# Mixture-of-experts stage of a two-layer trunk: experts' blocks in four even runs, weight gathers that skip a resident expert, outputs written by slot and gathered per token

## The chip, the core and the metric

The kernel runs on one core of a Trainium2 chip, in fp32. A core has TensorE (PE in the profile; its weight loads are PEld), VectorE (DVE), ScalarE (ACT), GpSimd (POOL) and SyncE (SP), and 16 DMA engines that all queues share. The metric is the device time of one launch in microseconds (us), as the median of three runs.

## The reference

A trunk of two layers over 256 context and 512 latent tokens of width 1024: attention and then a mixture of experts in layer 0, a diagonal state-space scan (S5) and then a mixture of experts in layer 1. The change is in the mixture of experts, which sees T = 768 tokens in layer 0 and 512 in layer 1:

```python
_, eidx = lax.top_k(jnp.where(emask, biased, -jnp.inf), TOP_K)     # 8 of 64 experts per token
gates = jnp.take_along_axis(scores, eidx, axis=1)
gates = gates / jnp.sum(gates, axis=-1, keepdims=True) * ROUTED_SCALE
...
def expert_block(args):
    xb, e = args
    return swiglu(xb, w_gate[e], w_up[e], w_down[e])               # 1024 -> 256 -> 1024
...
y = out[dest] * sw[:, None].astype(out.dtype)
routed = jax.ops.segment_sum(y, stok, num_segments=T)
return routed + swiglu(tok, sh_gate, sh_up, sh_down)
```

How many tokens an expert gets is data. With the inputs as drawn, the reference's routing gives in layer 0 counts from 391 down to 22, which are 129 blocks of up to 64 tokens, and in layer 1 counts from 252 down to 7, which are 95 blocks. The three weight matrices of an expert are 3.15 MB.

## The kernel before

A *body* of the expert loop works on four blocks of 64 tokens, in two *units* (`u`) of two blocks (`h`): 128 rows gathered into `XG[u]`, transposed on TensorE into `XT[u]`, gate and up products (32 matmuls of 64 x 128 by 512 columns, L772), silu and product, transposes of `HH[u]`, and the down products (16 matmuls, L757) of the *other* unit, whose output goes to `OS`. Slots 0 to 3 of the weight ring hold one expert each: slot 2u+h serves block h of unit u.

**What sets the order.** The experts are ranked by their counts and taken in 16 *quads* of four. A quad has as many bodies as its largest expert needs blocks, at least one. With the counts above that is 7+3+3+3+8*2+4*1 = 36 bodies in layer 0 and 4+3+4*2+10*1 = 25 in layer 1. SP loads the next quad's four gate/up pairs when the quad's last gate/up products are done (L446 ff.), and its four down matrices after the last down products: 12 DMAs of 1 MB at every change of quad, none between.

**POOL's part.** Per unit it gathers the 128 token rows from the scratch `f` by the indices `idxg` (L1774), and scatters the unit's output, already multiplied by its gates, with an add into one of two accumulators in DRAM (`acc`, L1779). The indices come from one-hot matmuls (`pick`, `slots`) that also carry the gates; rows that belong to no token go to a trash row. The accumulators are first filled with zeros by SP.

**After the loop.** SP waits until all scatters have landed, then loads four parts of 512 KB per 128-token tile; DVE adds them (L1482 to L1484), ACT takes the norm, DVE scales and adds to the residual `X` (L1489, L1490). Behind layer 0, DVE then waits for four rows of modulation and computes the S5 input for six tiles (L1683, L1684), and only then does S5 start. Behind layer 1 the result is stored.

**Elsewhere.** Between 242 and 538 us, beside attention, POOL computes S5's tables (L1846 ff.) in the buffer that `X` otherwise takes. SP loads their inputs, stores the results, and then loads `X` again (L633), which the residual after attention needs (L1756).

## Time and profile before

| | us |
|---|---|
| median of three runs (3170.01 to 3197.12) | 3184.56 |
| the profiled execution, its own time | 3177.77 |
| its span in the trace | 3176.0 |
| expert loop of layer 0, first gate/up matmul to last output | 795.2 to 1757.2 |
| expert loop of layer 1 | 2358.3 to 3127.0 |

All times below are microseconds from the start of the span. In a table by stages each line gives a stretch, its length, the busy time of each engine with its number of instructions, the TensorE clock granted (1.00 is 2.4 GHz), the mean busy share of the DMA engines and the bytes they moved per time. In a timeline each line has start, duration, engine, source line, operation, output<-input, and in brackets the idle time before it with what ended it; SPq is a DMA issued by SP. In a table of groups a line gives count, total busy time, mean duration of one in ns, and the idle time before the group.

### The profile page before, as it was taken

To read this page: it belongs to the slowest core of one execution; us is meant where nothing else is said; L and a number is where in the kernel's file an instruction comes from. 1 tells how busy PE (TensorE), PEld (TensorE's weight loads), DVE (VectorE), ACT (ScalarE), POOL (GpSimd) and SP (SyncE) were. 2 spreads that over 40 slices of the span, in tenths; PEclk is the share of its full clock that TensorE was granted. 3 is DMA by queue.
4 is the path that set the end of the run, shared out by engine and by line. 5 is a ranking of instruction groups with operands and counts; after the bars stand their busy time and mean duration, and the time that the engine had idled before them with its cause. 6 is when DMAs were issued, how large, how long until landed. Compare 5 with 4: busy or idle time off the path is not lost.

```text
span 3176.0 us, 37426 instructions
## 1 busy us (share of the span) xinstructions
PE 2486.1 (78%) x11709; PEld 1134.4 (36%) x11710; DVE 1078.7 (34%) x3031; ACT 568.9 (18%) x932; POOL 603.1 (19%) x554
## 2 busy tenths in 40 slices
PE   4578999999999999999986046279679999766663
PEld 0144444454343333333332036264433333322221
DVE  4233333233333333333322528811423333211114
ACT  1021222221111111111111234010211111111111
POOL 0008897000122112222111000000002222111110
PEclk8789999989999999999988558689799999988886
DMA  9953223136447779999999655361466799999997
GB/s 337 395 179 105 86 91 109 44 139 266 111 111 246 258 254 333 322 323 338 304 371 369 230 186 169 87 192 50 159 242 179 252 313 346 349 370 374 359 366 263
DMA packets 208221, 760.35 MB, mean 239 GB/s; under 512 B 50607, under 2 KB 63535, under 8 KB 155311
## 3 DMA queue, kind: packets, MB, share of 16 engines
q1 hardware_dynamic: 172316, 629.48, 51.8%
q0 software_dynamic: 35840, 130.04, 16.9%
q8 instruction: 37, 0.61, 0.1%
q14 instruction: 28, 0.22, 0.0%
HBM read 629.98 MB, written 125.27 MB: 238 GB/s over the span
## 4 chain that ended last, share of the span: by engine, by line
PE 56%; DMA 26%; DVE 10%; issue 4%; SPq 3%; ACT 1%; DVEq 0%; POOLq 0%; ACTq 0%
PE ps L772 17%; DMA sb_rows<-scratch_f,sb_idxg 11%; PE ps L757 8%; DMA sb_ring<-w_up 7%; PE ps L234 6%; DMA sb_ring<-ada_w 4%; PE ps L893 4%; PE ps L1045 3%; PE ps L723 2%; PE ps L977 2%; PE ps L934 2%; PE ps L1015 2%; PE ps L1014 2%; PE ps L1020 1%; DMA sb_ring<-scratch_acc 1%
## 5 line engine op out<-in xcount | busy, mean ns | idle before, releaser
L772 PE MATMUL ps<-sb_ring,sb_work 128*64 128x512 f32 x3904 | 890.9, 610 | 165.1 <-DMA sb_ring<-w_up 159.8
L772 PEld LDWEIGHTS ps<-sb_ring,sb_work 128*64 128x64 f32 x3904 | 293.8, 141 | 742.6 <-issue 741.5
L757 PE MATMUL ps<-sb_ring,sb_work 128*64 128x512 f32 x1952 | 452.1, 605 | 4.0 <-issue 2.8
L1774 POOL DMA_INDIRECT sb_rows<-scratch_f,sb_idxg x126 | 123.1, 977 | 1270.2 <-DVE sb_gateg L1414 1233.1
L1453 DVE TENSOR_TENSOR sb_work<-sb_work,ps 128x256 f32<-128x256 f32 x122 | 51.4, 421 | 822.4 <-ACT sb_work L1121 822.4
L1779 POOL DMA_INDIRECT scratch_acc<-sb_work,sb_idxs x122 | 202.4, 1659 | 170.1 <-DVE sb_work L1440 157.1
L1121 ACT ACTIVATE sb_work<-ps 128x256 f32<-128x256 f32 x122 | 46.9, 384 | 953.8 <-PE ps L772 953.8
L757 PEld LDWEIGHTS ps<-sb_ring,sb_work 128*64 128x64 f32 x1952 | 131.2, 138 | 234.3 <-issue 220.2
L234 PE MATMUL ps<-sb_ident,sb_rows 128*128 128x128 f32 x992 | 145.2, 290 | 65.1 <-DMA sb_rows<-scratch_f,sb_idxg 62.8
L1787 POOL TENSOR_TENSOR sb_work<-sb_work,sb_rows 128x256 f32<-128x256 f32 x10 | 7.4, 742 | 817.7 <-ACT sb_rows L1087 817.7
L1123 ACT ACTIVATE sb_work<-ps 128x1024 f32<-128x1024 f32 x122 | 125.0, 1024 | 163.8 <-PE ps L234 163.8
L1422 DVE SCALAR_TENSOR_TENSOR sb_work<-sb_iota_b,sb_work 128x384 bf16<-128x384 bf16 (+1 forms) x252 | 131.0, 561 | 54.2 <-issue 54.2
L1115 ACT ACTIVATE sb_work<-ps,sb_gates 128x512 f32<-128x512 f32 x122 | 83.8, 687 | 357.3 <-PE ps L757 357.3
L234 PEld LDWEIGHTS ps<-sb_ident,sb_rows 128*128 128x128 f32 x992 | 122.3, 195 | 70.2 <-DMA sb_rows<-scratch_f,sb_idxg 66.8
L234 PE MATMUL ps<-sb_ident,sb_work 128*128 128x128 f32 x392 | 83.6, 323 | 57.8 <-DVE sb_work L1684 53.7
L909 PE MATMUL ps<-sb_ring,sb_csl 128*32 128x512 f32 x384 | 62.6, 784 | 80.3 <-DMA sb_ring<-ada_w 80.2
L893 PE MATMUL ps<-sb_ring,sb_work 128*128 128x512 f32 x256 | 112.0, 600 | 11.5 <-DMA sb_ring<-w_glu 11.5
L1846 POOL TENSOR_TENSOR sb_x<-sb_x 128x512 f32<-128x512 f32 (+1 forms) x48 | 56.5, 1177 | 254.2 <-DMA sb_x<-s_b 250.6
L812 PE MATMUL ps<-sb_ident,sb_ring 96*128 96x96 f32 x64 | 13.8, 374 | 115.7 <-ACT sb_ring L1153 115.5
L1455 DVE COPY sb_work<-ps 128x256 f32<-128x256 f32 x122 | 51.8, 425 | 141.8 <-PE ps L234 141.8
L1440 DVE TENSOR_SCALAR sb_work<-ps,sb_gates 128x512 f32<-128x512 f32 x122 | 91.5, 750 | 1.8
L234 PEld LDWEIGHTS ps<-sb_ident,sb_work 128*128 128x128 f32 x392 | 64.8, 207 | 67.4 <-issue 42.4
(345 smaller groups left out, 2814.0 us busy)
## 6 DMA issues: line engine op xcount, KB each, us to landing
sb_ring<-w_gate SPq DMA_DIRECT2D x128, 1024.0 KB, 9.5
sb_ring<-w_up SPq DMA_DIRECT2D x128, 1024.0 KB, 13.7
sb_ring<-w_down SPq DMA_DIRECT2D x128, 1024.0 KB, 9.7
sb_ring<-ada_w SPq DMA_DIRECT2D x24, 2048.0 KB, 14.2
sb_x<-scratch_cc SPq DMA_DIRECT2D x16, 1152.0 KB, 5.3
sb_ring<-scratch_acc SPq DMA_DIRECT2D x30, 512.0 KB, 11.7
sb_rows<-scratch_mod SPq DMA_DIRECT2D x18, 512.0 KB, 9.9
scratch_w<-sb_x SPq DMA_DIRECT2D x32, 256.0 KB, 2.0
```

The lines of the kernel that those rows point to most:

```text
L234: ins = nc.tensor.transpose(dst[:, j * P:j * P + src.shape[0]], src[:, j::n], ident[0:src.shape[0], 0:src.shape[0]])
L723: mm = nc.tensor.matmul(PS[:, 4 + n % 2, :], HT[:, j, n * P:(n + 1) * P], gu_rhs(3, j), start=j == 0, stop=j == DC - 1)
L757: mm = nc.tensor.matmul(PS[h * HB:(h + 1) * HB, 4 + half, :], HHT[u][:, j, h * HB:(h + 1) * HB], dn_rhs(2 * u + h, j, half), start=j == 0, ...
L772: mm = nc.tensor.matmul(PS[h * HB:(h + 1) * HB, 2 + u, :], XT[u][:, j, h * HB:(h + 1) * HB], gu_rhs(2 * u + h, j), start=j == 0, stop=j == ...
L893: mm = nc.tensor.matmul(PS[:, 4 + 2 * (n % 2) + w, :], YT[:, j, m * P:(m + 1) * P], WG[h][:, j, w, :], start=j == 0, stop=j == DC - 1)
L1045: mm = nc.tensor.matmul(PS[:, 2 * (t % 2) + half, :], OT[:, h, t * P:(t + 1) * P], w_o[:, h, half * 512:(half + 1) * 512], start=h == 0, s ...
L1115: act.activation(OS[u][:, 0:512], PS[:, 4, :], ACT.Copy, scale=gates[:, u:u + 1]).then_inc(S(f"out_a{l}"), 1)
L1123: act.activation(XT[1 - u], bank2(0).rearrange("p (j n) -> p j n", j=DC), ACT.Copy).then_inc(S(f"xt_ready{l}"), 1)
L1422: ins = v.scalar_tensor_tensor(OH[k][:, N, h * HB:(h + 1) * HB], places, SHIFT[:, bass.ds(i, 1)], wanted, ALU.add, ALU.is_equal)
L1440: v.tensor_scalar(OS[u][:, 512:1024], PS[:, 5, :], gates[:, u:u + 1], None, ALU.mult).then_inc(S(f"out_v{l}"), 1)
L1774: pool.indirect_dma_start(out=dst, out_offset=None, in_=f_d[l][:, :], in_offset=bass.IndirectOffsetOnAxis(ap=idxg[:, u:u + 1], axis=0)).th ...
L1779: pool.indirect_dma_start(out=acc_d[l][u][:, :], out_offset=bass.IndirectOffsetOnAxis(ap=idxs[:, u:u + 1], axis=0), in_=src, in_offset=Non ...
```

## The change

Blocks of 64 tokens are numbered through in the order of the experts. With B = ceil(blocks/4) bodies, slot s takes blocks s*B to (s+1)*B-1. By the counts above B is 33 in layer 0 and 24 in layer 1. Each slot walks through its own run of experts, and a table `words` gives the expert of slot s in body i. The matrices of the first body are loaded by SP. For every later body POOL issues, per unit, four gathers of gate and up (indices `widg`) and two of down (`widd`), 128 rows of 8 KB each; where the slot's expert stays the same, 2^20 is added to the indices, which puts them out of bounds, and the rows are skipped. How many of the four slots take a new expert from one body to the next (a slot behind the last block counts as none):

| slots that change | 0 | 1 | 2 | 3 | 4 | transitions | experts loaded |
|---|---|---|---|---|---|---|---|
| layer 0 | 1 | 7 | 19 | 4 | 1 | 32 | 61 |
| layer 1 | 0 | 1 | 8 | 10 | 4 | 23 | 63 |

The outputs, no longer scaled, are written by POOL to their slots in a scratch `o` (two writes of 64 rows per unit). After the loop POOL gathers, per tile, the eight rows of every token (eight gathers of 128 rows); DVE multiplies three of them by their gates and adds, TensorE does the other five with diagonal matrices (`DIAG`), and the shared expert's output is loaded from `so`. The residual and, in layer 0, the S5 input follow tile by tile in one loop, with the modulation rows loaded ahead. Accumulators, zero fills, the trash row, the ranking of experts and the gates in `pick` are gone. Slots of `o` that may stay unwritten are filled once with finite values: 34 DMAs of 1 MB, issued by SP among the DMAs for S5's tables. As their source is a part of V, SP now waits for V before it loads the first table inputs.

```diff
@@ SP, mixture of experts
-            with sp.Fori(1, QUADS) as quad:
-                end = sp.value_load(units[0:1, bass.ds(quad - 1, 1)], min_val=1, max_val=P)
...
-                    for h in range(2):
-                        load_gu(u, h, e[2 * u + h])
...
+            load_first(3)
...
-                for m in range(4):
-                    a = m // 2 * (T + P) + n * P
-                    sp.dma_start(SUM[n] if m == 0 else SUMS[n % 4][m - 1], acc_d[l][m % 2][a:a + P, :]).then_inc(S(g + f"acc_in{n}"), 16)
+                sp.dma_start(SUM[n], so_d[l][n * P:(n + 1) * P, :]).then_inc(S(g + f"so_in{n}"), 16)
@@ SP, S5's tables
+            sp.wait_ge(S("v_ready_a"), AT)
+            sp.wait_ge(S("v_ready_v"), AT)
+            pieces = [(l, b) for l in range(2) for b in range(least[l], most[l])]
...
+                    sp.dma_start(rows, V[:, 0, :].unsqueeze(1).to_broadcast((P, RUNS * HB // P, D))).then_inc(S("filled"), 16)
...
             for m in range(NW):
+                fill(m)
                 sp.wait_ge(S("g_ready"), m + 1)
@@ DVE, body
+                    if not first:
+                        v.wait_ge(S(f"gu_in{u}_{l}"), i * 64)
                     v.wait_ge(S(f"idx_mm{l}"), b + 1)
-                    one_hot(u, rank_at(v, ahead, u), nxt)
+                    one_hot(u, nxt)
+                    v.tensor_copy(widg[:, 2 * u:2 * u + 2].unsqueeze(2), WIDX[:, 2 * u:2 * u + 2, bass.ds(nxt, 1)]).then_inc(S(f"widg_ready{l}"), 1)
@@ DVE, after the loop
+                for k in range(MIX):
+                    ins = v.tensor_scalar(DIAG[n % 2][k], ident[:, :], G8[:, n, k:k + 1], None, ALU.mult)
...
+                for k in range(MIX, TOP_K):
+                    W(v.scalar_tensor_tensor(SUM[n], GB[n % 2][k], G8[:, n, k:k + 1], SUM[n], ALU.mult, ALU.add))
+                v.wait_ge(S(g + "mix_mm"), Z("mix_mm") + n + 1)
+                v.tensor_tensor(SUM[n], SUM[n], bank2(2 * (n % 2)), ALU.add).then_inc(S(g + "sum_ready"), 1)
@@ POOL
+                    pool.indirect_dma_start(out=slot(s)[:, m * 2048:(m + 1) * 2048], out_offset=None,
+                                            in_=I[name].rearrange("l e (p j) n -> (l e p) (j n)", p=P),
+                                            in_offset=bass.IndirectOffsetOnAxis(ap=index[:, s:s + 1], axis=0),
+                                            bounds_check=(l + 1) * N_EXP * P - 1, oob_is_err=False).then_inc(done, 16)
...
                     pool.wait_ge(S(f"idx_ready{l}"), b + 3)
                     pool.wait_ge(S(f"xt_tp{l}"), b + 1)
-                    gather(XG[u], u, S(f"xg_in{u}_{l}"))
+                    gather(XG[u], f_d[l], idxg[:, u:u + 1], S(f"xg_in{u}_{l}"))
+                    pool.wait_ge(S(f"gu_mm{l}"), b + 1)
+                    pool.wait_ge(S(f"widg_ready{l}"), b + 1)
+                    for h in range(2):
+                        weights(("w_gate", "w_up"), 2 * u + h, widg, S(f"gu_in{u}_{l}"))
                     if not (first and u == 0):
-                        add(1 - u, b + 1)
+                        pool.wait_ge(S(f"dn_mm{l}"), b)
+                        pool.wait_ge(S(f"widd_ready{l}"), b)
+                        for h in range(2):
+                            weights(("w_down",), 2 * (1 - u) + h, widd, S(f"dn_in{1 - u}_{l}"))
+                        write(1 - u, i + u - 1, b + 1)
...
+                if n >= 2:
+                    pool.wait_ge(S(g + "sum_ready"), Z("sum_ready") + n - 1)
+                for k in range(TOP_K):
+                    m = n * TOP_K + k
+                    gather(GB[n % 2][k], o_d[l], DSTU[:, m:m + 1], S(g + f"row_in{n % 2}"))
```

On POOL, in the loop's body, one unit of two in layer 0 before: a gather of token rows and a scatter.

```order
L1814 REGISTER_ALU
L1815 REGISTER_ALU
L1774 DMA sb_rows<-scratch_f,sb_idxg 128x1024
L1779 DMA scratch_acc_0<-sb_work,sb_idxs 1792x1024
L1828 UNCONDITIONAL_BRANCH
```

The same unit now:

```order
L1803 REGISTER_ALU
L1804 REGISTER_ALU
L1761 DMA sb_rows<-scratch_f,sb_idxg 128x1024
L1767 DMA sb_ring<-w_gate,sb_widg 128x2048
L1767 DMA sb_ring<-w_up,sb_widg 128x2048
L1767 DMA sb_ring<-w_gate,sb_widg 128x2048
L1767 DMA sb_ring<-w_up,sb_widg 128x2048
L1767 DMA sb_ring<-w_down,sb_widd 128x2048 x2
L1797 ISA
L1797 DMA scratch_o<-sb_work 64x1024
L1797 ISA
L1797 DMA scratch_o<-sb_work 64x1024
```

Six weight gathers have come in between the gather of token rows and the write, and the scatter has become two writes: nine DMAs on POOL's queue per unit where two stood.

On DVE, behind the last output of layer 0, one tile of the middle of the new loop (`sb_ring` holds the gathered rows and the modulation rows):

```order
L1451 TENSOR_SCALAR sb_rows<-sb_ident,sb_work 128x128 x5
L1456 SCALAR_TENSOR_TENSOR sb_work<-sb_ring,sb_work 128x1024 x3
L1458 TENSOR_TENSOR sb_work<-sb_work,ps 128x1024
L1463 RECIPROCAL sb_rs<-sb_sd 128x1
L1464 SCALAR_TENSOR_TENSOR sb_work<-sb_work,sb_rs,sb_rows 128x1024
L1465 TENSOR_TENSOR sb_x<-sb_x,sb_work 128x1024
L1471 RECIPROCAL sb_rs<-sb_sd 128x1
L1473 SCALAR_TENSOR_TENSOR sb_work<-sb_x,sb_rs,sb_ring 128x1024
L1474 TENSOR_TENSOR sb_work<-sb_work,sb_ring 128x1024
```

The adds of four loaded parts are replaced by five diagonals, three multiply-adds and one add from PSUM, and the residual and the S5 input, which stood in loops of their own, now alternate with them.

## Rows read from the trace of the kernel before

**Rows 1.** Busy times by stages: tables, both expert loops, parts of them, both ends

```profile
core 0: us, PE busy (x) PEld busy (x) DVE busy (x) ACT busy (x) POOL busy (x), PEclk, DMA share, GB/s
250.00:538.00 288.00, 261.31 (x831) 130.84 (x829) 105.44 (x198) 73.50 (x148) 267.43 (x288) 0.99 0.28 88
795.20:1757.20 962.00, 881.12 (x4608) 349.58 (x4608) 299.69 (x1078) 150.88 (x216) 187.60 (x143) 0.97 0.82 278
814.80:946.40 131.60, 131.60 (x706) 52.65 (x705) 46.08 (x165) 23.07 (x34) 28.80 (x22) 1.00 0.41 88
1626.20:1746.10 119.90, 79.15 (x386) 30.55 (x385) 25.07 (x90) 12.59 (x19) 15.76 (x12) 0.81 0.97 368
2358.30:3127.00 768.70, 626.52 (x3100) 245.99 (x3100) 194.98 (x748) 104.77 (x150) 130.67 (x99) 0.91 0.89 319
2797.10:3117.30 320.20, 212.71 (x993) 81.73 (x993) 62.63 (x240) 33.52 (x48) 42.62 (x32) 0.82 0.97 367
```

**Rows 2.** Groups: ScalarE's copy of `XT`, one per unit, in each loop

```profile
L1123 ACT ACTIVATE sb_work<-ps 128x1024 f32<-128x1024 f32 x72 | 73.8, 1024 | 100.4 <-PE ps L234 100.4
...
L1123 ACT ACTIVATE sb_work<-ps 128x1024 f32<-128x1024 f32 x50 | 51.2, 1024 | 63.4 <-PE ps L234 63.4
```

**Rows 3.** Groups of the whole program: gate and up products, and POOL's scatter

```profile
L772 PE MATMUL ps<-sb_ring,sb_work 128*64 128x512 f32 x3904 | 890.9, 610 | 165.1 <-DMA sb_ring<-w_up 159.8 <-issue 2.9 <-ACT sb_work L1107 2.4
L1779 POOL DMA_INDIRECT scratch_acc<-sb_work,sb_idxs x122 | 202.4, 1659 | 170.1 <-DVE sb_work L1440 157.1 <-issue 6.9 <-DMA scratch_acc<-sb_work,sb_idxs 6.0
```

**Rows 4.** DMA queues of the whole program: packets, MB, share of 16 engines

```profile
q1 hardware_dynamic: 172316, 629.48, 51.8%
q0 software_dynamic: 35840, 130.04, 16.9%
```

**Rows 5.** DMA rate between 1764 and 1800 us, in 40 slices: plain loads alone

```profile
GB/s 0 36 291 296 419 310 396 405 419 419 405 419 419 428 423 401 423 410 405 423 387 419 414 401 423 401 410 419 396 414 414 401 423 401 410 419 264 23 0 0
```

**Rows 6.** POOL: token gathers (ns min/median/max, first and last start), and timeline pieces

```profile
L1774 POOL DMA_INDIRECT sb_rows<-scratch_f,sb_idxg x126: 944/973/1152, 783.7 to 3120.7; - x126
...
785.04 0.98 POOL L1774 DMA_INDIRECT sb_rows<-scratch_f,sb_idxg  x1 [0.32 <-issue]
...
817.97 0.94 POOL L1774 DMA_INDIRECT sb_rows<-scratch_f,sb_idxg  x1 [8.36 <-DVE sb_gateg L1414]
...
2338.42 1.25 POOL L1794 DMA_DIRECT2D sb_spare<-sb_cst  x2
```

**Rows 7.** Timeline behind the loop of layer 0: first load, a wait, last input tile

```profile
1764.74 0.32 SPq L463 DMA_DIRECT2D sb_work<-scratch_acc  x1
...
1831.21 1.28 DVE L1683 SCALAR_TENSOR_TENSOR sb_work<-sb_x,sb_rs,sb_rows 128x1024 f32<-128x1024 f32 x1 [11.41 <-DMA sb_rows<-scratch_mod]
...
1844.80 1.22 DVE L1684 TENSOR_TENSOR sb_work<-sb_work,sb_rows 128x1024 f32<-128x1024 f32 x1
```

**Rows 8.** Timeline behind the loop of layer 1: first load and last add

```profile
3134.26 0.33 SPq L463 DMA_DIRECT2D sb_work<-scratch_acc  x1
...
3170.65 1.23 DVE L1490 TENSOR_TENSOR sb_x<-sb_x,sb_work 128x1024 f32<-128x1024 f32 x1
```

**Rows 9.** S5's tables: first inputs, `X` loaded again, its first use; V's copies

```profile
242.51 1.33 SPq L604 DMA_DIRECT2D sb_x<-s_b  x2
...
538.32 0.81 SPq L633 DMA_DIRECT2D sb_x<-ctx  x2
...
618.94 1.28 DVE L1756 SCALAR_TENSOR_TENSOR sb_work<-ps,sb_rs,sb_work 128x1024 f32<-128x1024 f32 x1
...
L1711 DVE COPY sb_work<-ps x6: 690/690/691, 277.4 to 294.6; 128x512 f32<-128x512 f32 x6
```

**Rows 10.** DMA issues: the larger zero fill, KB and us to landing

```profile
scratch_acc<-sb_rows SPq DMA_DIRECT2D x1, 7168.0 KB, 21.4
```

**Rows 11.** Timeline ahead of the loop of layer 1: the first token gather, and its waiter

```profile
2346.37 1.01 POOL L1774 DMA_INDIRECT sb_rows<-scratch_f,sb_idxg  x1 [6.70 <-DVE sb_gateg L1414]
...
2355.09 1.97 PE L234 MATMUL ps<-sb_ident,sb_rows 128*128 128x128 f32 x8 [8.44 <-DMA sb_rows<-scratch_f,sb_idxg]
```

More of the change, by code:

```diff
@@ L789, in body @@
                         pe.wait_ge(S(f"out_v{l}"), b)
-                        down(1 - u, quad if u else before)
+                        down(1 - u, None if first else i * 32)
             body(0, True)
+            pe.wait_ge(S(g + "dn_first1"), Z("dn_first1") + 32)
             with pe.Fori(0, -(-most // TURNS)) as q:
@@ L1133, in moe_act @@
                             body(i, False)
[L1134 removed]
+            output(1, act.snap(bodies * 2, min_val=1, max_val=2 * most), act.snap(bodies * 32, min_val=32, max_val=32 * most))
             for n in range(NT):
```

489 lines of the change are left out of this document (234 added, 255 removed).

## The prediction

> **What bounds the kernel now.** I read the busy times by stages first, since the expert loops are 962 and 769 of 3176 us and the change is about them [rows 1]. The reader is to see two regimes. In the first stretch of layer 0 (814.8 to 946.4, eleven units inside one quad) PE is busy 131.6 of 131.6 us at a granted clock of 1.00: 11.96 us a unit, 23.9 us a body, with the DMA engines at 0.41. In the last stretch of layer 1 (2797.1 to 3117.3, eight bodies of quads with one body each) PE is busy for two thirds, its clock is down to 0.82 and the DMA engines are at 0.97: 40.0 us a body. The last three bodies of layer 0 are the same, 119.9 us [rows 1]. The groups then say whom PE waits for: 159.8 of its 165.1 us of idle time ahead of the gate/up products end with the load of `w_up` [rows 3]. So a body costs 23.9 us where weights are resident and 40.0 us where all four slots are exchanged. 36 bodies of 23.9 are 860 us of layer 0's 962, and 25 are 598 us of layer 1's 769; the rest, 102 and 171 us, is weights arriving in lumps of 12.6 MB. The 72 and 50 units in the groups [rows 2] are the 36 and 25 bodies that the routing's counts give, so I trust those counts for the new rule as well.
>
> **What a megabyte costs.** Behind layer 0's loop plain loads run alone at mostly 400 to 420 GB/s [rows 5]: I take 411, or 2.43 us per MB. Now the queue that POOL feeds: 16.9% of 3176 us is 537 us for 130.0 MB [rows 4]. The 126 token gathers of 0.524 MB are 66.1 MB, at 2.43 us some 160 us, so the 122 scatters with an add (64.0 MB) took 376 us, 5.9 us per MB. The body of 40.0 us tells the same: 0.97 of it is 38.8 us, 12.58 MB of weights take 30.6, the gathers 2.5, which leaves 5.7 us for 1.05 MB of scatters. A plain write should cost 2.5. So the change takes some 3 us of DMA time from every body besides spreading the weights.
>
> **The loops.** A body with k new experts moves 3.146 k + 2.1 MB, in 2.43 us per MB: 12.7 us for k = 1, 20.4 for 2, 28.0 for 3, 35.7 for 4. Up to k = 2 PE's 23.9 us cover it. Layer 0 has 27 transitions of k up to 2, four of 3 and one of 4: 27 x 23.9 + 4 x 28.0 + 35.7 = 793, with the first body 817, and 7 us for a slow first product and the last down and output: 824 us, against 962, **-138**. Layer 1: 9 x 23.9 + 10 x 28.0 + 4 x 35.7 = 638, with the first body and the ends 669, against 769, **-100**. The bound above: at 2.65 us per MB (the 0.97 share over 367 GB/s in [rows 1]) k = 3 costs 30.6 and k = 4 costs 38.9, +14 and +39 us together. The bound below: every body at 23.9 us is 796 and 581 us; slots do not run ahead of their body, so I give that no weight.
>
> **POOL in the loop.** This is the term that the trace does not show. POOL had two DMAs a unit, busy 28.8 us in eleven units [rows 1]; it gets nine. What they cost: a token gather of 128 rows of 4 KB takes 0.97 us, 0.94 to 1.15 whatever runs beside it, and up to 0.32 us lie between two [rows 6]. A weight gather has 128 rows too, of 8 KB. From below it is 0.97, from above twice that; and a skipped one costs between nothing and as much. I take 1.30, by the row with as many indices. The rule of the Trainium skill that bears on it: for 1 MiB to 128 partitions GpSimd writes eight data descriptor pairs per engine, one per row of 8 KB (DMA: Bandwidth & Descriptors, The descriptor swizzle); by it the work is that of a token gather, and the sum stays. A write has 64 rows with its address in a register: 0.63 us by the two small DMAs that took 1.25 [rows 6], at most 1.66 by the scatter [rows 3]; I take 1.0. A body is 14 x 1.30 + 4 x 1.0 = 22.2 us, against PE's 23.9. It fits, at 93%: any more than 1.44 us per weight gather makes POOL the bound. The order on POOL matters too. The token gather waits for DVE's indices, which come a little earlier (seven small operations became two), and only behind it stand the weights, though their slot is free sooner. They have 12 us until they are needed; two experts' gate and up are 4.2 MB, 10.2 us and the token rows' 1.3 in front, so a double change in one unit is just late, which k = 3 and 4 contain.
>
> **DVE and PE in the loop.** DVE loses seven small operations a unit and gains two, and waits for `gu_in` at the head of a unit, where PE waits for the same; behind it PE has 7 us of products before `pick` needs the one-hots. DVE is busy 46 of 131.6 us [rows 1]. PE's work is the same. I cost these at nothing; without that cover a unit would grow by the one-hots' 1.1 us.
>
> **Behind the loops.** Per tile eight gathers of 0.524 MB are 10.2 us of DMA, and 8 x 1.30 = 10.4 us on POOL. DVE has per tile five diagonals (0.2 us each), three multiply-adds of 1.28, an add of 1.23, and the residual's 2.7; with the S5 input's 2.7 in layer 0 that is 11.5 to 12 us, so there DVE sets the pace. Layer 0: gathers start at about 1763, as the loads did [rows 7]; the first tile has landed at 1775.5, six tiles of 11.9 and a last latency of 3 give 1850, against 1846 for the last row in [rows 7]. The 11.41 us that DVE waited for modulation rows [rows 7] go, and that pays for most. **+4.** Layer 1: gathers from 1 us before the 3134.3 of [rows 8], four tiles of 10.4, then 12 us of sum, norm and residual, end the last add at 3186 against 3171.9: **+14.**
>
> **Ahead of the loops.** In layer 1 PE waited 8.44 us for the first token rows, whose gather waited 6.70 us for its indices [rows 11]. The indices now come a tile of the shared expert earlier, so the gather starts behind POOL's last product and six small DMAs, at about 2342 in place of 2346: **-4.** In layer 0 four more small DMAs (2.5 us) stand against 3 us of matmuls for ranks and permutation that are gone: 0. DVE's 24 new operations for the gates, some 0.5 us each, run beside the shared expert and the first loads.
>
> **S5's tables.** SP's first load of inputs moves from 242.5 to behind V's last copy, 295.3 [rows 9], 53 us later. `X` was loaded again from 538.3, landed by about 550, and PE's third output tile needs it only two products after its first use at 618.9, at about 630 [rows 9]: 80 us of cover, so 27 are left. The 34 fills are 2.8 us each by the zero fill (7.3 MB in 21.4 us less 2, [rows 10]) in a stage with the DMA engines at 0.28 [rows 1]; beside 0.9 us of its own traffic each of the first 32 table items, 3.6 us long, grows to 4 at least: 12 to 20 us. Hidden, with little left; I add **+3.**
>
> **The sum** is made against the profiled execution's 3177.8 us: -138 - 100 + 4 + 14 - 4 + 3 = -221, so 2957. The median shown is 6.8 us above that execution: 2964 us.
>
> **Rivals.**
>
> *POOL is the bound, mildly.* A weight gather between 1.44 and 1.96 us. The loops follow POOL at 12 x + 6.6 us a body; with 57 bodies the kernel comes out between 2964 and 3184. For it: 93% by my own count, and bounds that reach 1.94. Against: the skill's count of descriptors, and no gather of 126 over 1.15 us [rows 6]. I take 3070 as its middle.
>
> *POOL is the bound, and the kernel slower.* From 1.96 us on. If the time goes by bytes, 2 x 0.97 + 0.32 = 2.26 us make a body of 33.7 us, 57 are 1921, with ends 1935 against 1731: +204, and +17 of the other terms: some 3406 us.
>
> *The weights come slower or queue ahead of token rows.* Now both share one queue. At 3.0 us per MB k = 2 costs 25.2, over PE's 23.9, k = 3 costs 34.6 and k = 4 44.0: 883 and 779 us, 3133 in all. Before, the queue fed by POOL had one gather at a time, so nothing shows a long queue of them.
>
> *The skip saves nothing.* If skipped rows move all the same, each body moves 14.7 MB: 57 x 35.7 = 2035, some 3520 us.
>
> *DVE holds up POOL behind the loops.* Gathers do not proceed while DVE works on long fp32 rows: 10.4 us of them per tile in the gaps, ten tiles, +100: 3064. The gathers in the loop stayed at 0.97 us beside DVE's work [rows 6], but that is seldom SBUF to SBUF. The Trainium skill has such a lock between DVE and the descriptors that GpSimd writes (SBUF — State Buffer, SBUF: two separate sides); its figure, 620 ns that become 3100, would add 2.5 us to each gather that meets one.
>
> *`X` is late* behind the fills: +40, 3004.
>
> **Chances.** Forecast 0.50 (own range 2920 to 3030, by the rate's bounds and 1.6 us a gather in layer 0); POOL mild 0.17; POOL slower 0.12; slow weights 0.10; DVE against POOL 0.05; no skip 0.03; `X` late 0.03. The range 2920 to 3185 holds all of these but the two slow ones, 0.82 less a little. A difference of 1% (32 us) is about what a measurement of this kernel tells from none. Faster than 3152: the forecast, three quarters of mild POOL, seven tenths of slow weights, DVE and `X`: 0.78. Within 1%: 0.07. Slower: 0.15.
>
> **What would show it.** In the profile after: 33 and 24 bodies (66 and 48 copies of `XT`); units of 12.0 us in layer 0 except some 10; POOL's weight gathers under 1.44 us; the DMA engines at about 0.85 in layer 1's loop and no scatter; PE's waits spread over many bodies and ending in a DMA by `widg`, not in a POOL instruction; the last add 15 to 20 us further behind the loop of layer 1. The forecast is wrong if units in layer 0 are evenly longer than 12 us with POOL busy throughout.

## The result, and the profile after

| | before | after |
|---|---|---|
| median, us | 3181.36 (4 runs) | 3076.32 (4 runs, 3072.05 to 3086.41) |
| profiled span, us | 3176.0 | 3070.3 |

The ratio is 0.9679, with a 95% interval of 0.9652 to 0.9705: 3.2% faster. The forecast was 2964, 6.9% below the median it was given. The direction is right, and the time lies in the wide range of 2920 to 3185 us, though outside the forecast's own 2920 to 3030. The gain is less than half of the one forecast: 106 us of span in place of 221.

The same places in both traces give the account. A loop runs from its first gate/up product to its last output. An end runs from there to the last S5 input tile (layer 0) or the last add (layer 1).

| stretch | before | after | change | forecast |
|---|---|---|---|---|
| start to shared expert of layer 0 | 711.3 | 718.1 | +6.8 | +3 |
| from there to the loop | 83.9 | 82.3 | -1.5 | 0 |
| loop of layer 0 | 962.0 | 850.1 | -111.9 | -138 |
| end of layer 0 | 88.8 | 144.7 | **+55.9** | +4 |
| S5, to the shared expert of layer 1 | 447.5 | 448.5 | +1.0 | 0 |
| from there to the loop | 64.8 | 59.7 | -5.0 | -4 |
| loop of layer 1 | 768.7 | 671.3 | -97.4 | -100 |
| end of layer 1 | 45.0 | 91.5 | **+46.5** | +14 |

Of the 115 us that are missing, 84 lie behind the loops and 26 in the loop of layer 0. In the table by stages (tables, a clean stretch, the loop and the end of layer 0, the same of layer 1), with the columns of [rows 1]:

```profile
250.00:538.00 288.00, 260.21 (x815) 129.19 (x814) 102.39 (x194) 72.76 (x147) 220.15 (x229) 0.98 0.54 197
961.50:997.30 35.80, 35.80 (x194) 14.21 (x192) 9.54 (x27) 6.02 (x9) 24.53 (x28) 1.00 0.92 330
800.40:1650.50 850.10, 811.77 (x4224) 321.26 (x4224) 209.51 (x590) 132.38 (x198) 538.18 (x587) 0.98 0.85 311
1650.50:1795.20 144.70, 65.88 (x120) 27.14 (x120) 66.96 (x90) 18.61 (x37) 53.58 (x53) 0.72 0.66 241
2303.40:2974.70 671.30, 607.90 (x2976) 238.94 (x2976) 141.48 (x431) 96.30 (x144) 384.90 (x425) 0.95 0.95 376
...
2974.70:3066.20 91.50, 42.57 (x80) 17.60 (x80) 34.44 (x49) 7.06 (x13) 35.40 (x38) 0.74 0.63 233
```

The reader is to see two things. In the loops PE is busy most of the time (95% in layer 0, 91% in layer 1); layer 1's has the DMA engines at 0.95, which points to the transfers as its limit. In the end of layer 0 nothing is full: PE is busy 66 of 144.7 us, DVE 67, POOL 54, the DMA engines 0.66. Such a stretch waits in turns.

The groups that answer to [rows 2], one copy of `XT` per unit in each loop (33 and 24 bodies):

```profile
L1098 ACT ACTIVATE sb_work<-ps 128x1024 f32<-128x1024 f32 x66 | 67.6, 1024 | 55.8 <-PE ps L234 55.8
...
L1098 ACT ACTIVATE sb_work<-ps 128x1024 f32<-128x1024 f32 x48 | 49.2, 1025 | 38.5 <-PE ps L234 38.5
```

Groups of the whole program, as [rows 3]: gate/up products, two of the three kinds of weight gathers, the writes.

```profile
L733 PE MATMUL ps<-sb_ring,sb_work 128*64 128x512 f32 x3648 | 851.2, 621 | 100.5 <-DMA sb_ring<-w_up,sb_widg 96.1
...
L1767 POOL DMA_INDIRECT sb_ring<-w_up,sb_widg x228 | 227.8, 999 | 69.5 <-issue 69.5
L1767 POOL DMA_INDIRECT sb_ring<-w_down,sb_widd x224 | 222.2, 992 | 68.2 <-issue 67.6
...
L1797 POOL DMA_DIRECT2D scratch_o<-sb_work x228 | 129.0, 570 | 0.2
```

POOL's gathers of output rows behind the loops (ns min/median/max):

```profile
L1761 POOL DMA_INDIRECT sb_ring<-scratch_o,sb_work x80: 934/941/1983, 1659.0 to 3037.1; - x80
```

Here a weight gather costs POOL 1.0 us and 0.3 between two, the 1.30 that was taken, and a write 0.57 in place of 1.0. The queue that POOL feeds moved 553.88 MB; 61 and 63 experts of 3.146 MB, 118 token gathers, 80 gathers of output rows (0.524 MB each) and 228 writes of 0.262 MB are 553.7, so the skip leaves out what it should.

**Where layer 0's loop waits.** Of its 65 distances between copies of `XT`, ten are 15 to 20.5 us, 172.6 us together; the first is 9.5, and the other 54 lie within 1 us of 12.0. By the routing's counts nine of the ten are units whose two slots both change while not both did in the unit before (the tenth, in body 20, is not explained). Four more such units stand right behind one of the nine, and these come in 12.0. The packets of 8 KB in the trace bear the counts out: 124 experts in all, and 13 such units in layer 0. One of the nine, PE, POOL and the maker of the token indices in a timeline:

```profile
923.43 4.46 PE L733 MATMUL ps<-sb_ring,sb_work 128*64 128x512 f32 x20
...
927.98 1.14 PE L234 MATMUL ps<-sb_ident,sb_rows 128*128 128x128 f32 x8
...
929.96 0.16 DVE L1365 SCALAR_TENSOR_TENSOR sb_idxg<-ps,sb_it 128x1 uint32<-128x1 f32 x1
...
931.02 1.00 POOL L1761 DMA_INDIRECT sb_rows<-scratch_f,sb_idxg  x1 [2.00 <-DVE sb_idxg L1365]
932.33 1.02 POOL L1767 DMA_INDIRECT sb_ring<-w_gate,sb_widg  x1 [0.30 <-issue]
...
936.57 0.99 POOL L1767 DMA_INDIRECT sb_ring<-w_up,sb_widg  x1 [0.30 <-issue]
...
948.07 8.47 PE L733 MATMUL ps<-sb_ring,sb_work 128*64 128x512 f32 x32 [3.13 <-DMA sb_ring<-w_up,sb_widg]
```

The slots are free when the products end at 927.8, but POOL stands before the token gather until 931.0, and the weights are asked for from 932.3 on: 4.5 us later. PE is ready for them at 944.9. The rate of the DMA engines in that window, 40 slices of 0.625 us from 924 on, shows that nothing moved from about 925.9 to 929:

```profile
GB/s 426 238 21 1 0 1 0 1 216 203 236 170 13 26 118 275 380 157 170 236 275 367 249 301 393 433 393 419 406 419 419 419 419 380 354 348 400 381 413 439
```

The wait is 3.1 us, and the products behind it take 8.47 us in place of 7.04; the granted clock is 0.83 there, where it was 1.00 before PE stood still. So a wait of 3.1 costs 4.7: the unit takes 16.7 us in place of 12.0.

**Where the end waits.** The middle of layer 0's end, PE and DVE (sum of one tile, then the steps before the next diagonals):

```profile
1712.98 11.77 PE L772 MATMUL ps<-sb_ring,sb_rows 128*128 128x512 f32 x20 [5.02 <-DVE sb_rows L1451]
1732.43 10.59 PE L772 MATMUL ps<-sb_ring,sb_rows 128*128 128x512 f32 x20 [7.67 <-DVE sb_rows L1451]
1750.69 11.69 PE L772 MATMUL ps<-sb_ring,sb_rows 128*128 128x512 f32 x20 [7.67 <-DVE sb_rows L1451]
...
1724.86 1.22 DVE L1458 TENSOR_TENSOR sb_work<-sb_work,ps 128x1024 f32<-128x1024 f32 x1 [8.10 <-PE ps L772]
...
1731.31 1.06 DVE L1451 TENSOR_SCALAR sb_rows<-sb_ident,sb_work 128x128 f32<-128x128 f32 x5
1732.29 3.92 DVE L1456 SCALAR_TENSOR_TENSOR sb_work<-sb_ring,sb_work 128x1024 f32<-128x1024 f32 x3
1743.13 1.22 DVE L1458 TENSOR_TENSOR sb_work<-sb_work,ps 128x1024 f32<-128x1024 f32 x1 [6.92 <-PE ps L772]
```

PE waits 7.67 us for the diagonals, and DVE 7 to 8 us for PE's twenty products: 10.6 + 7.7 = 18.3 us a tile. A part of the products' time is the clock. The tile of 1713 in two halves:

```profile
1712.98:1718.90 5.92, 5.92 (x7) 2.53 (x8) 3.71 (x3) 0.45 (x3) 4.84 (x4) 0.50 0.88 291
1718.90:1724.75 5.85, 5.85 (x14) 2.28 (x12) 0.00 (x0) 0.00 (x0) 1.87 (x2) 1.00 0.95 341
```

Behind its wait PE runs at a granted clock of 0.50, a product every 0.85 us, then at 1.00, one every 0.43 us. Twenty at 1.00 would take 8.6 us, an estimate from that spacing, so the turns alone would be about 16.3 us a tile and the lower clock adds the other 2 to 3.

And the first tile comes late. Its gathers start at 1659.0, and PE and DVE begin on it at 1684.3, 25.3 us later. In these 25.3 us the DMA engines are full, and more than half of what they move is what SP loads (the two queues in that window: packets, MB, share; then PE's waits in the end of layer 0):

```profile
q1 hardware_dynamic: 1440, 5.24, 54.0%
q0 software_dynamic: 1280, 4.70, 46.8%
```

```profile
PE ps L772 <- DMA sb_ring<-scratch_o,sb_work: 34.7, 1, 34.7
PE ps L772 <- DVE sb_rows L1451: 30.4, 5, 7.7
```

### The profile page after: what moved, and what is told of

It is laid out like the page before. It is cut to its first block, busy times and chain, and to the rows that moved or that the text cites. A ratio compares the mean times of both kernels' runs of the same rounds, so it can differ in the third digit from the quotient of the medians.

```text
span 3070.3 us, 35102 instructions
## 1 busy us (share of the span) xinstructions
PE 2507.1 (82%) x11363; PEld 1137.9 (37%) x11363; DVE 979.6 (32%) x2334; ACT 542.2 (18%) x911; POOL 1298.7 (42%) x1420
## 3 DMA queue, kind: packets, MB, share of 16 engines
q0 software_dynamic: 145056, 553.88, 47.8%
## 4 chain that ended last, share of the span: by engine, by line
PE 61%; DMA 19%; DVE 10%; issue 6%; POOL 1%; ACT 1%; SPq 0%; POOLq 0%; DVEq 0%; ACTq 0%
PE ps L733 20%; DMA sb_ring<-w_up,sb_widg 11%; PE ps L717 9%; PE ps L234 4%; DMA sb_ring<-ada_w 4%; PE ps L865 4%; PE ps L772 4%; PE ps L1017 3%; PE ps L949 2%; PE ps L906 2%; PE ps L987 2%; PE ps L986 2%; PE ps L992 1%; PE ps L682 1%; DVE sb_rows L336 1%
## 5 line engine op out<-in xcount | busy, mean ns | idle before, releaser
L733 PE MATMUL ps<-sb_ring,sb_work 128*64 128x512 f32 x3648 | 851.2, 621 | 100.5 <-DMA sb_ring<-w_up,sb_widg 96.1
L733 PEld LDWEIGHTS ps<-sb_ring,sb_work 128*64 128x64 f32 x3648 | 281.8, 143 | 655.3 <-issue 605.5
L717 PE MATMUL ps<-sb_ring,sb_work 128*64 128x512 f32 x1824 | 416.5, 598 | 2.1 <-DVE sb_work L1408 2.1
L1767 POOL DMA_INDIRECT sb_ring<-w_gate,sb_widg x228 | 236.2, 1036 | 73.2 <-issue 73.2
L1767 POOL DMA_INDIRECT sb_ring<-w_up,sb_widg x228 | 227.8, 999 | 69.5 <-issue 69.5
L1767 POOL DMA_INDIRECT sb_ring<-w_down,sb_widd x224 | 222.2, 992 | 68.2 <-issue 67.6
L717 PEld LDWEIGHTS ps<-sb_ring,sb_work 128*64 128x64 f32 x1824 | 120.8, 136 | 212.7 <-issue 199.1
L772 PE MATMUL ps<-sb_ring,sb_rows 128*128 128x512 f32 x200 | 108.4, 706 | 108.2 <-DMA sb_ring<-scratch_o,sb_work 61.7
L1408 DVE COPY sb_work<-ps 128x512 f32<-128x512 f32 x114 | 78.8, 691 | 344.2 <-PE ps L717 344.2
L234 PE MATMUL ps<-sb_ident,sb_rows 128*128 128x128 f32 x928 | 133.0, 287 | 7.7 <-DMA sb_rows<-scratch_f,sb_idxg 7.7
L234 PE MATMUL ps<-sb_ident,sb_work 128*128 128x128 f32 x376 | 81.5, 327 | 59.4 <-DVE sb_work L1671 54.3
L1797 POOL DMA_DIRECT2D scratch_o<-sb_work x228 | 129.0, 570 | 0.2
L1090 ACT ACTIVATE sb_work<-ps 128x512 f32<-128x512 f32 x114 | 68.1, 597 | 337.1 <-PE ps L717 337.1
L865 PE MATMUL ps<-sb_ring,sb_work 128*128 128x512 f32 x256 | 113.0, 605 | 11.1 <-DMA sb_ring<-w_glu 11.1
## 6 DMA issues: line engine op xcount, KB each, us to landing
scratch_o<-sb_work POOLq DMA_DIRECT2D x228, 256.0 KB, 10.4
```

Of the source, the lines that this page charges most:

```text
L234: ins = nc.tensor.transpose(dst[:, j * P:j * P + src.shape[0]], src[:, j::n], ident[0:src.shape[0], 0:src.shape[0]])
L717: mm = nc.tensor.matmul(PS[h * HB:(h + 1) * HB, 4 + half, :], HHT[u][:, j, h * HB:(h + 1) * HB], dn_rhs(2 * u + h, j, half), start=j == 0, ...
L733: mm = nc.tensor.matmul(PS[h * HB:(h + 1) * HB, 2 + u, :], XT[u][:, j, h * HB:(h + 1) * HB], gu_rhs(2 * u + h, j), start=j == 0, stop=j == ...
L772: mm = nc.tensor.matmul(PS[:, 2 * (n % 2) + half, :], DIAG[n % 2][k], GB[n % 2][k][:, half * 512:(half + 1) * 512], start=k == 0, stop=k = ...
L865: mm = nc.tensor.matmul(PS[:, 4 + 2 * (n % 2) + w, :], YT[:, j, m * P:(m + 1) * P], WG[h][:, j, w, :], start=j == 0, stop=j == DC - 1)
L1408: v.tensor_copy(OS[u][:, 512:1024], PS[:, 5, :]).then_inc(S(f"out_v{l}"), 1)
```

## Experiments

All edits are of the changed kernel; "..." marks code left out. A run's two *ends* are given as layer 0, layer 1. Ratios are to the kernel before, whose medians beside them were 3176 to 3179 us.

### Does POOL or the weights' arrival set the loops?

```diff
-W(v.tensor_scalar(SAME, SAME, float(1 << 20), float(l * N_EXP * P), ALU.mult, ALU.add))
+W(v.tensor_scalar(SAME, SAME, 0.0, float((1 << 20) + l * N_EXP * P), ALU.mult, ALU.add))
```

> Change: 2^20 is added to the indices of every weight gather, so all are issued and all are skipped; bodies behind the first compute with the first body's weights, and the outputs are not the reference's. It prices the weights' arrival and POOL's work apart. Theory (transfers that come late): units are 12.0 us throughout, the loop of layer 0 takes about 800 us in place of 850, that of layer 1 about 585 in place of 671, the total is about 2930; POOL's gathers keep their 1.0 us each and their gaps of 0.30. Rival (POOL's queue of instructions sets some units): units of 15 to 18 us stay where both slots of a unit would have changed, and the loops stay above 830 and 640 us.

Measured: 2926.93 us in one run; the kernel leaves out every weight load behind the first body, and its outputs are not the reference's. The two loops in its table by stages:

```profile
801.80:1594.40 792.60, 789.71 (x4224) 313.84 (x4224) 210.29 (x590) 132.38 (x198) 539.34 (x587) 1.00 0.36 92
2250.40:2830.80 580.40, 577.54 (x2976) 228.63 (x2976) 143.50 (x431) 96.28 (x144) 383.64 (x425) 0.99 0.36 93
```

POOL is as busy as before (539 us in layer 0) and PE is busy in all but 3 us. So the time of POOL's instructions sets no unit; the weights' arrival costs 57.5 us in layer 0 (850.1 against 792.6) and 90.9 in layer 1. The ends stay as they were, 144.6 and 90.4 us.

### Is it the order on POOL that makes weights late?

Three orders of a unit's gathers: tokens first (the change), weights first (e5), tokens between the two slots' weights (e6).

The edit of e6 (in e5 both slots' weights stand ahead of the token gather):

```diff
+                    pool.wait_ge(S(f"gu_mm{l}"), b + 1)
+                    pool.wait_ge(S(f"widg_ready{l}"), b + 1)
+                    weights(("w_gate", "w_up"), 2 * u, widg, S(f"gu_in{u}_{l}"))
                     pool.wait_ge(S(f"idx_ready{l}"), b + 3)
                     pool.wait_ge(S(f"xt_tp{l}"), b + 1)
                     gather(XG[u], f_d[l], idxg[:, u:u + 1], S(f"xg_in{u}_{l}"))
-                    pool.wait_ge(S(f"gu_mm{l}"), b + 1)
-                    pool.wait_ge(S(f"widg_ready{l}"), b + 1)
-                    for h in range(2):
-                        weights(("w_gate", "w_up"), 2 * u + h, widg, S(f"gu_in{u}_{l}"))
+                    weights(("w_gate", "w_up"), 2 * u + 1, widg, S(f"gu_in{u}_{l}"))
```

> Change: in each unit POOL issues the four gate/up gathers ahead of the token gather, in place of behind it. Theory (request too late): in the changed kernel POOL stands 1.7 to 3 us in every unit before the token gather, whose indices come 4 us after the slots are free, and the gate/up rows of a unit whose two slots change (4.2 MB, 10.2 us, and the 0.5 MB of tokens in front) come 3 to 5 us late; so the request 3.5 to 4 us earlier takes away most of a wait, and the loop of layer 0 shrinks from 850 to 815 to 830 us. As the token rows (XG) now queue behind 4.2 MB, they may be the late ones: then about 2 us a double change stay. Layer 1, whose loop has the DMA engines at 0.95, gains little: 671 to 655 to 668. Total 3035 to 3060. Rival (DMA rate bounds both): both loops stay within 5 us.

> Change: POOL issues gate/up of the unit's first slot, then the token gather, then gate/up of the second slot. Theory (request too late): the first slot's 2.1 MB have landed before the token rows are asked for, the second slot's are asked for at the same time as before but find the queue empty, so both token rows and weights are in time: units with a double change take 12 to 13.5 us in place of 16.7 to 18.2, the loop of layer 0 is 810 to 820 us, better than with all four in front. Layer 1, at a DMA share of 0.95, 655 to 668. Total 3025 to 3055. Rival: no change in either loop.

| order | loop of layer 0 | layer 1 | median | ratio |
|---|---|---|---|---|
| tokens first | 850.1 | 671.3 | 3076.32 | 0.9679 [0.9652, 0.9705] |
| weights first | 905.7 | 723.1 | 3178.44 | 0.9992 [0.9965, 1.0019] |
| split | 824.5 | 664.4 | 3037.77 | 0.9570 [0.9543, 0.9597] |

PE's waits in the loop of layer 0: first of the changed kernel, then of weights first, then of split:

```profile
PE ps L733 <- DMA sb_ring<-w_up,sb_widg: 35.5, 14, 5.6
```

```profile
PE ps L234 <- DMA sb_rows<-scratch_f,sb_idxg: 77.2, 24, 6.6
```

```profile
PE ps L234 <- DMA sb_rows<-scratch_f,sb_idxg: 19.6, 17, 2.4
PE ps L733 <- DMA sb_ring<-w_up,sb_widg: 2.3, 6, 1.2
```

The split is near what was expected: 824.5 us in layer 0 for 810 to 820, the rest inside its ranges. Weights first was a miss: 815 to 830 was expected and 905.7 came. The waits for weights go, as they should, but the token rows now arrive behind up to 4.2 MB in the same queue, and are late 24 times by 3.2 us on average, where 2 us a double change was expected. So one line's place on POOL's queue is worth 81 us in layer 0 alone, and with the worst order the whole change would have brought nothing: the prediction's rival "queue ahead of token rows" exists, only not in the order in which the change puts them.

### Do DVE and TensorE take turns in the ends?

e1 makes the next tile's diagonals early, at the head of a tile, and those of tile 0 ahead of the loop; e2 gives TensorE three rows of eight.

```diff
             def sums(n):
+                if n + 1 < NT:
+                    diagonals(n + 1)
...
+            diagonals(0)
```

```diff
-MIX = 5
+MIX = 3
```

> Change: in the loop behind the expert loops DVE makes the diagonals of tile n+1 at the head of tile n, in place of those of tile n behind the residual and the S5 input of the tiles before. Theory (chain): in the changed kernel TensorE waits 7.67 us a tile for the diagonals (L772 behind L1451) and DVE 6.9 to 8.1 us for TensorE's twenty products (L1458 behind L772), so the two take turns, 10.6 + 7.7 = 18.3 us a tile, where the prediction had 11.9. Then the waits of L772 for L1451 go, the tiles come every 12 to 13 us (gathers 10.4 + some 2.5 to land + 10.6 + 1.2 us for two tiles), the end of layer 0 shrinks from 144.7 to about 117 us, that of layer 1 from 95.6 to about 84, the total by about 35 to 40 us to 3035. Rival (transfers): the eight gathers of a tile, issued when a sum frees its buffers, set the pace; then the tiles stay 16 to 18 us apart, L772 waits for the gathers instead, and the total stays within 10 us.

> Change: TensorE takes three of a token's eight rows in place of five, DVE five in place of three. Same work in all, same gathers. Theory (chain): TensorE's share falls from 20 products (10.6 us) to 12 (6.4 us), DVE's multiply-adds (5 x 1.28 = 6.4) run beside them, and behind them come DVE's 7.3 us: 13.7 us a tile in layer 0, about 11 in layer 1. The end of layer 0 goes from 144.7 to about 120 us, that of layer 1 from 95.6 to about 82; total about 3035. If DVE alone set the pace, as the prediction had it (11.9 us of DVE work a tile), two more multiply-adds and two fewer diagonals would make each tile 2.2 us longer instead, and the total 15 us longer. If the transfers set it, nothing changes.

e1: 3051.06 us, ratio 0.9611 [0.9595, 0.9627]; the ends are 127.6 and 84.4 us, where 117 and 84 were expected. e2: 3044.64 us, 0.9581 [0.9564, 0.9597]; ends of 126.4 and 81.5, where 120 and 82 were expected. The steps between sums fall from 17.1 us on average to 13.6 (e1) and 14.1 (e2, where 13.7 was expected). The sign of e2 decides: more work on DVE makes the end shorter, so DVE's work did not set the pace. In e1 the expected even 12 to 13 us did not come: tiles come in pairs, 8.6 and then 19.1, 11.4, 18.6, 10.4 us apart, and the profile has no wait of PE for the diagonals any more (PE's waits in that end):

```profile
PE ps L772 <- DMA sb_ring<-scratch_o,sb_work: 35.0, 1, 35.0
PE ps L772 <- issue: 19.2, 4, 9.3
```

DVE begins its multiply-adds of the third tile at 1723.3, 15.1 us after that tile's gathers started at 1708.2. They could start only when a sum had freed one of two buffers: the next limit, tried in e10.

### The loads beside the first gathers

```diff
             for n in range(NT):
+                if n >= 2:
+                    sp.wait_ge(S(g + "sum_ready"), Z("sum_ready") + n - 1)
                 sp.dma_start(SUM[n], so_d[l][n * P:(n + 1) * P, :]).then_inc(S(g + f"so_in{n}"), 16)
+                if l == 0 and n == 2:
+                    for k, (q, r) in enumerate([(1, 0), (0, 0), (1, 1), (0, 1)]):
...
```

> Change: behind the loops only two tiles of the shared expert's output are loaded at once (1 MB); the other four (two in layer 1) and the four modulation rows of S5 (2 MB) wait for the first sum. Theory: the first tile is worked on 25.3 us after the first gather in layer 0 and 17.6 us in layer 1, where the prediction had 12.5, because 5.2 and 2.1 MB of SP's loads move beside the gathers, and the second tile's gathers too. Without 4.1 MB of them in front (10 us at 411 GB/s) the first sum of layer 0 comes 6 to 10 us sooner and the last too; in layer 1, 1 MB or 2.5 us: total 8 to 12 us lower. Rival: the loads only move to where they delay the later tiles; then the first sum is earlier and the last one is not.

3075.34 us, 0.9681 [0.9665, 0.9698]: no difference to the changed kernel that can be measured, where 8 to 12 us were expected. In the trace the first sum of layer 0 starts 34.5 us behind the last output in place of 44.7, but the last one only 6.7 us sooner, the end of layer 0 is 138.0 us and that of layer 1 91.2. So the loads did delay the first tile by 10 us, and moving them gives a third of it back to the later tiles.

### The fills

SP's part behind the second load of `X`; the wait for V and the fills among the tables are gone, and the other 14 fills stand behind the router's weights:

```diff
             for t in range(AT):
                 sp.dma_start(X[:, t, :], x_rows[t]).then_inc(S("x_in"), 16)
+            sp.wait_ge(S("v_ready_a"), AT)
+            sp.wait_ge(S("v_ready_v"), AT)
+            fill(sp, range(0, 20))
...
```

> Change: the 34 fills of 1 MB leave the S5 tables; 20 are issued behind the second load of X, 14 behind the router's weights, and only they wait for V, so the tables start at about 244 us again. Theory: the fills beside attention cost it some 5 us (first use of X at 628.0 against 618.9 us before, 1.9 of which is there from the first instructions on; between 395 and 435 us attention loses 5 us in which the granted clock is 0.93 in place of 1.00). Then the first use of X comes at about 621 to 623 us and the total is 3 to 7 us lower, unless the late fills hold up the rows that SP loads for the residual. Rival: the loss is chance or lies in the tables' own order, and the first use of X stays near 628.

3066.98 us, 0.9662 [0.9645, 0.9679], 9 us below the changed kernel's median; the intervals overlap, so the total alone doesn't show it. In the trace `X` is first used at 620.2 us (628.2 with the fills beside attention, 618.9 before), and the shared expert starts at 709.9 against 718.1. Nowhere was `X` late. The time from 400 to 450 us, first of this kernel, then of the changed one:

```profile
400.00:450.00 50.00, 43.42 (x146) 21.38 (x145) 19.22 (x38) 15.14 (x32) 47.43 (x60) 1.00 0.30 93
```

```profile
400.00:450.00 50.00, 44.31 (x140) 21.24 (x139) 19.86 (x40) 15.58 (x32) 42.16 (x44) 0.93 0.67 247
```

Of the seven traces with fills beside attention six have a slice of 50 us below 1.00 between 300 and 600 us (0.91 to 0.99), though in the slice shown PE is busy nine tenths of the time, and the first use of `X` at 623 to 641 us; of the six with late fills (this one and e8 to e12) five hold 1.00 and one has a slice at 0.97, with the first use at 620 to 625 us. That is a coincidence of several traces, not a cause shown.

### All together

> Change: the diagonals early, the split of the weight gathers around the token gather, the late loads behind the loops and the late fills, all together. If the four causes (DVE and TensorE taking turns, 29 us over both ends; weights asked for too late, 30 to 40 us in layer 0; loads before the first gathers, 8 to 12; fills beside attention, 6 to 9) are separate, their gains add: 3076 - 25 - 35 - 10 - 9 = about 2997, near the 2964 that the prediction gave. If two of them share one limit (the DMA engines), the sum is 10 to 30 us short: 3010 to 3025.

3006.67 us, 0.9451 [0.9435, 0.9467]. The gains nearly add: 10 us are short of 2997. The loops are 829.3 and 668.0, the ends 123.5 and 80.0, and the sums of layer 0 come in pairs again (8.8, 25.1, 11.4, 21.5, 10.4 us apart), as the two buffers would have it.

The next four go at the ends. e9: e8 with the loads at once again and three rows on TensorE. e10: e9 with 20 single row buffers in turn. e11: e10 with the late loads. e12: e11 with four rows on TensorE.

The edit that e10 adds:

```diff
-        GB = [[RING[:, (8 * k + m) * D:(8 * k + m + 1) * D] for m in range(TOP_K)] for k in range(2)]
+        GB = [[RING[:, (8 * n + m) % 20 * D:((8 * n + m) % 20 + 1) * D] for m in range(TOP_K)] for n in range(AT)]
...
-                if n >= 2:
-                    pool.wait_ge(S(g + "sum_ready"), Z("sum_ready") + n - 1)
                 for k in range(TOP_K):
                     m = n * TOP_K + k
+                    if m >= 20 and (k == 0 or m % 4 == 0):
+                        pool.wait_ge(S(g + "sum_ready"), Z("sum_ready") + (m - 20) // TOP_K + 1)
...
```

> Change: diagonals early, split weight gathers, late fills, and TensorE takes three rows of eight; the loads behind the loops all at once again. Two limits are left in the tails: two buffers of eight rows (gathers 10.2 us, some 5 to land, products 6.4, add 1.2: 23 to 25 us for two tiles) and DVE's own work (0.6 + 6.4 + 1.2 + 2.7 + 2.7 = 13.7 us a tile in layer 0, 11.0 in layer 1). Theory (two buffers were the next limit after the turns of DVE and TensorE): the pairs of 8.8 and 25.0 us become even, 12.5 to 14 us a tile; ends of 118 to 124 us and 77 to 80 us against 123.5 and 80.0 with five rows and the late loads; total 3000 to 3010. Rival (the loads of the shared expert's output matter more): the first sum is 10 us later than with the late loads and nothing wins it back: ends of 130 and 84, total 3015 to 3020.

> Change: as the one before, with the gathered rows in 20 single buffers in turn in place of two sets of eight, so that half of a tile's gathers need only the sum of the tile three before. Theory (two buffers limit layer 1, DVE's work layer 0): tiles of layer 1 come every 11 to 12 us, 3 to 5 us less in its end; layer 0 stays at 13.7 us a tile, within 4 us. Total 3 to 8 us below the one before. Rival (DMA rate: 4.7 MB a tile at 411 GB/s are 11.4 us and the loads of the shared expert stand in front): no change at either end.

> Change: as the one before, and the late loads behind the loops again. With 20 row buffers, 10.5 MB of gathers can be in flight at once. Theory: the first sum of layer 0 comes 8 to 10 us sooner than in the one before (32 us behind the last output, against 41 to 44), and as DVE's 13.7 us a tile are the limit from there on, the end comes 8 to 10 us sooner too (in the kernel with late loads alone 3 of 10 us were given back): ends of 110 to 115 and 75 to 78 us, total about 2990 to 2998. Rival: the later loads delay DVE's multiply-adds, which add into the loaded tile; then the last sum is where it was.

> Change: as the one before with four rows of eight on TensorE. DVE: 0.8 + 5.1 + 1.2 + 5.4 = 12.5 us a tile in layer 0, TensorE 16 products, about 8.5 us beside it. If DVE's work is the limit, as in the prediction's sum for this stage, each tile of layer 0 is 1.2 us shorter: 4 to 6 us in all, total about 2985 to 2993. If gathers or their 11.4 us of transfers a tile are, no change within 2 us.

| kernel | median | ratio | ends | first and last sum of layer 0 behind the last output |
|---|---|---|---|---|
| e9 | 2998.13 | 0.9428 [0.9395, 0.9461] | 120.7, 76.1 | 38.8, 106.3 |
| e10 | 2983.87 | 0.9395 [0.9366, 0.9425] | 116.1, 70.1 | 40.4, 101.6 |
| e11 | 2993.10 | 0.9413 [0.9380, 0.9446] | 113.0, 71.0 | 28.7, 98.5 |
| e12 | 2982.42 | 0.9387 [0.9359, 0.9415] | 109.4, 71.7 | 30.6, 94.9 |

In e9 the pairs of layer 0 are gone, as expected (the last three steps are 13.6, 13.6 and 13.9 us), though its first two are 10.2 and 16.1; in layer 1 they stay (8.6, 19.0, 10.5). e10 shows the end of layer 0 at the pace of DVE's work, with no wait left on DVE from 1690 us on (one sum, a tile's other work, the next sum):

```profile
1693.13 1.22 DVE L1463 TENSOR_TENSOR sb_work<-sb_work,ps 128x1024 f32<-128x1024 f32 x1
1694.27 0.15 DVE L1468 RECIPROCAL sb_rs<-sb_sd 128x1 f32<-128x1 f32 x1
1694.46 1.29 DVE L1469 SCALAR_TENSOR_TENSOR sb_work<-sb_work,sb_rs,sb_rows 128x1024 f32<-128x1024 f32 x1
...
1699.58 0.67 DVE L1452 TENSOR_SCALAR sb_rows<-sb_ident,sb_work 128x128 f32<-128x128 f32 x3
1700.16 6.56 DVE L1461 SCALAR_TENSOR_TENSOR sb_work<-sb_ring,sb_work 128x1024 f32<-128x1024 f32 x5
1706.76 1.22 DVE L1463 TENSOR_TENSOR sb_work<-sb_work,ps 128x1024 f32<-128x1024 f32 x1
```

13.6 us from sum to sum, as the sum of the operations gives. Layer 1 gains 6.0 us by the buffers, more than the 3 to 5 expected: its sums now come 8.7, 11.7 and 11.2 us apart, so there the two buffers were the limit. The end of layer 0 is 4.6 us shorter, where at most 4 were expected, and the total 14 us lower for 3 to 8 expected; in the traces 7.8 of that lie in layer 1's loop, which the edit does not touch. In e11 the first sum is 11.7 us sooner and the last 3.1, so the rival holds for most of it; its total is not below e10's, and what it is above lies in stretches that the edit does not touch (the loop of layer 1 is 665.7 in e10 and 675.7 in e11; in the kernels with the split it lies between 664 and 676). In e12 the last three steps between sums are 12.5, 12.5 and 11.7 us, again DVE's sum, and the end of layer 0 is 3.6 us shorter, for 4 to 6 expected. The intervals of e10 and e12 overlap; both are 6% below the kernel before and 3% below the changed one.

## Why the prediction was wrong in size

**Right: what a body moves and what POOL's work costs.** 66 and 48 copies of `XT`; a weight gather of 1.30 us with its gap; no scatter; layer 1's loop 671.3 us against 669, with the DMA engines at 0.95 where 0.85 was expected. That match is partly luck: the working spread the time over whole bodies with k = 3 or 4, while in the trace 20 of layer 1's 47 distances between copies are 12.6 to 19.5 us, single units as in layer 0, and with the split order that loop takes 664 to 676 us. The two rivals with POOL as the bound are out: e4 keeps all of POOL's work and runs at PE's pace. The prediction took a weight gather's work to be that of a token gather, from the row and from the Trainium skill's count of descriptors (DMA: Bandwidth & Descriptors, The descriptor swizzle), one per row of 8 KB. The trace agrees: medians of 0.99 and 1.01 us against 1.00 for a token gather. DVE slows POOL's gathers behind the loops only a little: 80 gathers with a median of 941 ns, the longest 1983. The rival after the lock in the Trainium skill (SBUF — State Buffer, SBUF: two separate sides) had 3100 for those that meet one; no gather came near it, and whether DVE's operations there take that lock at all is not shown. "The skip saves nothing" and "`X` late" did not happen. One slip in the chances: the rivals that the wide range holds add up to 0.85 with the forecast, not 0.82. The median of the changed kernel is near the 3070 of "POOL mildly bound", by other causes: a time that fits says nothing for a mechanism.

**Failed first: "so there DVE sets the pace", the terms +4 and +14.** The working listed what DVE and POOL do in a tile, 11.9 and 10.4 us, and gave TensorE's twenty products no term (in layer 0 DVE was to set the pace, in layer 1 POOL's gathers), nor the order of DVE's queue: the diagonals of the next tile stand behind the sum that waits for TensorE. Two engines that feed each other in both directions add up, 18.3 us here, unless one is a tile ahead. e1 and e2 show this from two sides. The first landing was mis-sized too: 12.5 us taken for 4.2 MB of gathers, when SP's 5.2 MB and the first 0.5 MB of the second tile move beside them, 25.3 us measured; e7 takes 10 us off the first sum. In layer 0 the late start is 15.5 us of the 52 missing (33.8 us behind the last output against 18.3), the pace and what follows the last sum the other 36.5. Of these a part is the lower clock behind PE's waits: six tiles' products took 65.9 us, and 120 at 1.00 would take some 52, an estimate from their spacing. In layer 1 the sums come 11.2, 19.7 and 16.5 us apart, where 10.4 us of gathers were to set the pace. With the turns and the two buffers gone (e10, e12) DVE does set the pace in layer 0, 13.6 and 12.5 us.

**Failed second: "Up to k = 2 PE's 23.9 us cover it", in the term -138.** It counted a body's megabytes against a body's time. But in the timeline above a unit's slots are free 17.1 us before they are needed (927.8 to 944.9) and asked for only 12.6 us before (932.3), and two experts' gate and up with the token rows in front are 11.5 us by the prediction's own rate. The text named this ("a double change in one unit is just late") and then left it to k = 3 and 4, though seven of the 19 bodies with k = 2 have both changes in one unit, and four of the nine late units stand in them. The 4.5 us between the free slot and the request, which come of the order on POOL, had no term, nor had the clock behind a wait (3.1 us late cost 4.7). The loop with the split order takes 824.5 us, 25.6 less (824 to 832 in all six kernels with it), so the order was worth most of the 26 that are missing. That this is the forecast's 824 is in part luck: in that trace 21 of the 65 distances are 12.5 to 15.2 us, where the sum had five long bodies.

**Small, and as forecast or near it.** Ahead of layer 1's loop PE waits 5.76 us for the first token rows, where it waited 8.44 [rows 11], and the stretch is 5.0 us shorter for a forecast of 4:

```profile
2300.11 1.97 PE L234 MATMUL ps<-sb_ident,sb_rows 128*128 128x128 f32 x8 [5.76 <-DMA sb_rows<-scratch_f,sb_idxg]
```

The fills: +3 forecast, +6.8 measured, of which e3 gets 8 back.

The rival "weights slower or queue ahead of token rows" was tied to a rate of 3.0 us per MB, which is not what happened: layer 1's loop moved 376 GB/s at a share of 0.95, 2.5 us per MB. Its queueing half is real in e5.

## What to carry to other kernels

For every stage that is new, give each engine a row in the sum, TensorE too, and then ask in which direction they wait for each other: work that goes from one engine to a second and back takes the sum of both unless a piece of the next tile is done ahead. Where a transfer has a deadline, compare it with the time from when its buffer is free to when it is used, per unit, and look for what stands between the release and the request on the queue that issues it; a mean over a body hides both. A gather with little data that is needed soon should not stand behind large ones in the same queue, nor make them wait for its indices: put it between them.
